# Gating layers of an eight-core decoder trunk: the projections v and z by Strassen's scheme of seven products

## The edit

In the gating layers v (in stages 1, 4 and 5) and z (in all four) are computed as 2x2 block products by Strassen's scheme: seven products of 4 matmuls for each of the blocks that took eight. For v the blocks are pairs of tiles of 512 channels and the two halves of the positions; two chunks with their partners, here called a pair, make 14 products. For z they are the two channel blocks of a group and the two position halves; the seven products of a group are interleaved with its u (4 x 8 matmuls, as before) and its mixed v. The sums of weights and hidden states and the sums of products go to VectorE, two copies for each set of seven to ScalarE; of v, VectorE now takes a part of the copies to SBUF. v lies where y is written later, there are four gate buffers in place of two, and a fifth weight buffer takes one tile of v and one of the output projection.

The diff, cut to its core:

```diff
...
+                    self.weight_sums(s, "v", nq)
+                    n0, n1 = 2 * nq, 2 * nq + 1
+                    for nb in (n0, n1):
+                        self.load((s, "v", nb), GSLOT if nb == 2 else None)
...
+                        for nq in range(2):
+                            A11, A12 = halves(wait_tile((s, "v", 2 * nq)))
+                            A21, A22 = halves(wait_tile((s, "v", 2 * nq + 1)))
+
+                            def product(part, tc, left, right, fresh):
+                                b, _ = N.psum[s, part, "v", nq, tc]
+                                for k in range(4):
+                                    i = e.matmul(banks[b][:, :], lhsT=left[:, k, tc * 128:(tc + 1) * 128], rhs=right[:, k, :], start=(fresh and k == 0), stop=(k == 3), skip_group_check=True)
                                 i.then_inc(full[b], 1)
...
+                            def m2(tc):
+                                product("a2", tc, hq[1][0], A12, False)
+
+                            def m7(tc):
+                                wait_emptied((s, "b1", "v", nq, tc))
+                                e.wait_ge(wsum_vec, N.wsum[s, "v", nq, 2])
+                                product("b2", tc, hsum[2], vsum[2], False)
+
+                            def m3(tc):
+                                e.wait_ge(wsum_vec, N.wsum[s, "v", nq, 3])
+                                product("c", tc, hq[1][1], vsum[3], False)
...
+                            def m4(tc):
+                                wait_emptied((s, "b2", "v", nq, tc))
+                                product("b3", tc, hsum[3], A22, False)
+
+                            for t0 in (0, 2):
+                                m1(t0)
+                                m5(t0)
+                                m1(t0 + 1)
+                                m5(t0 + 1)
+                                m6(t0)
+                                m2(t0)
+                                m6(t0 + 1)
+                                m7(t0)
+                                m2(t0 + 1)
+                                m3(t0)
+                                m7(t0 + 1)
+                                m4(t0)
+                                m3(t0 + 1)
+                                m4(t0 + 1)
...
+                    for g in range(8):
+                        wait_tile((s, "uz", g))
+                        W = uz_tile(s, g)
+                        Z11, Z12, Z21, Z22 = (W[:, jj, 1, 4 * kh:4 * kh + 4, :] for jj in range(2) for kh in range(2))
+                        S = zsum[g % 2]
...
                             for q in range(4):
                                 tc = tb * 4 + q
-                                i = e.matmul(banks[b][:, q * 128:(q + 1) * 128], lhsT=v_sb[:, tc, j * 128:(j + 1) * 128], rhs=wsTs[g % 2][:, tc, :], start=True, stop=True)
+                                i = e.matmul(banks[b][:, q * 128:(q + 1) * 128], lhsT=y_sb[:, j, tc * 128:(tc + 1) * 128], rhs=wsTs[g % 2][:, tc, :], start=True, stop=True)
                             i.then_inc(full[b], 1)
...
+                        bank_for((s, "a1", "z", g))
+                        product("a1", Z11, hq[0][0], True)
+                        bank_for((s, "e", "z", g))
+                        e.wait_ge(wsum_vec, N.wsum[s, "z", g, 0])
+                        product("e", S[:, 0], hsum[0], True)
+                        u_group(0, 0)
+                        wait_emptied((s, "a1", "z", g))
+                        e.wait_ge(wsum_vec, N.wsum[s, "z", g, 2])
+                        product("b1", S[:, 1], hsum[1], False)
+                        product("a2", Z12, hq[1][0], False)
+                        u_group(0, 1)
+                        e.wait_ge(wb_done, uz_count(s, g))
+                        if g == 0:
+                            wait_emptied((s, "v", 3, NTC - 1) if s == 0 else (s, "b3", "v", 1, 3))
+                        m_group(0, 0)
...
+                        wait_emptied((s, "b1", "z", g))
+                        e.wait_ge(wsum_vec, N.wsum[s, "z", g, 2])
+                        product("b2", S[:, 2], hsum[2], False)
+                        e.wait_ge(wsum_vec, N.wsum[s, "z", g, 3])
+                        product("c", S[:, 3], hq[1][1], False)
+                        m_group(0, 1)
+                        u_group(1, 0)
+                        wait_emptied((s, "b2", "z", g))
+                        product("b3", Z22, hsum[3], False)
+                        m_group(1, 0)
+                        u_group(1, 1)
+                        m_group(1, 1)
...
+                        def seed(tc):
+                            a = wait_full((s, "a1", "v", nq, tc))
+                            b, n = N.psum[s, "b1", "v", nq, tc]
+                            e.wait_ge(emptied[b], n - 1)
+                            e.activation(out=banks[b][:, :], in_=banks[a][:, :], func=AF.Copy).then_inc(emptied[a], 1)
+
+                        def fifth(tc, before):
+                            b = wait_full((s, "e", "v", nq, tc))
+                            if before:
+                                e.wait_ge(copied_v, N.copied[(s,) + before])
+                            e.activation(out=tm[tc % 2][:, :], in_=banks[b][:, :], func=AF.Copy).then_inc(emptied[b], 1)
+
+                        def output_11(tc):
+                            b = wait_full((s, "a2", "v", nq, tc))
+                            square_v(s, n0, tc, banks[b][:, :])
+                            copy_v(n0, tc, b)
+
+                        for t0 in (0, 2):
+                            t1 = t0 + 1
+                            for tc in (t0, t1):
+                                seed(tc)
+                                fifth(tc, (n1, tc + 2) if t0 else (n1 - 2, tc + 6) if nq else None)
+                            output_11(t0)
+                            wait_emptied((s, "b2", "v", nq, t0))
+                            square_v(s, n1, t0 + 4, tm[0][:, :])
+                            output_11(t1)
+                            b = wait_full((s, "c", "v", nq, t0))
+                            square_v(s, n0, t0 + 4, banks[b][:, :])
+                            wait_emptied((s, "b2", "v", nq, t1))
+                            square_v(s, n1, t1 + 4, tm[1][:, :])
+                            b = wait_full((s, "b3", "v", nq, t0))
+                            square_v(s, n1, t0, banks[b][:, :])
+                            b = wait_full((s, "c", "v", nq, t1))
+                            square_v(s, n0, t1 + 4, banks[b][:, :])
+                            b = wait_full((s, "b3", "v", nq, t1))
+                            square_v(s, n1, t1, banks[b][:, :])
...
+                        a = wait_full((s, "a1", "z", g))
+                        b, n = N.psum[s, "b1", "z", g]
+                        e.wait_ge(emptied[b], n - 1)
+                        e.activation(out=banks[b][:, :], in_=banks[a][:, :], func=AF.Copy).then_inc(emptied[a], 1)
+                        b = wait_full((s, "e", "z", g))
+                        e.activation(out=tm[0][:, :], in_=banks[b][:, :], func=AF.Copy).then_inc(emptied[b], 1)
+                        b = wait_full((s, "a2", "z", g))
+                        silu(0, 0, banks[b][:, :]).then_inc(emptied[b], 1)
+                        next_square(0)
+                        b = wait_full((s, "c", "z", g))
+                        silu(0, 1, banks[b][:, :]).then_inc(emptied[b], 1)
+                        wait_emptied((s, "b2", "z", g))
+                        silu(1, 1, tm[0][:, :]).then_inc(silu22_done, 1)
+                        next_square(1)
+                        b = wait_full((s, "b3", "z", g))
+                        silu(1, 0, banks[b][:, :]).then_inc(emptied[b], 1)
...
+            def v_weight_sum(sx, nq, i):
...
+                if i == 0:
+                    e.wait_ge(w_in[slot1][0], m1)
+                    e.tensor_tensor(out=vsum[0], in0=A21, in1=A22, op=ALU.add).then_inc(wsum_vec, 1)
+                elif i == 1:
+                    e.wait_ge(w_in[slot][0], m)
+                    e.wait_ge(wsum_vec, N.wsum[sx, "v", nq, 0])
+                    e.tensor_tensor(out=vsum[1], in0=vsum[0], in1=A11, op=ALU.subtract).then_inc(wsum_vec, 1)
...
+            def z_weight_sums(sx, g):
...
+                e.tensor_tensor(out=S[:, 0], in0=Z21, in1=Z22, op=ALU.add).then_inc(wsum_vec, 1)
+                e.tensor_tensor(out=S[:, 2], in0=Z11, in1=Z21, op=ALU.subtract).then_inc(wsum_vec, 1)
+                e.wait_ge(wsum_vec, N.wsum[sx, "z", g, 0])
+                e.tensor_tensor(out=S[:, 1], in0=S[:, 0], in1=Z11, op=ALU.subtract).then_inc(wsum_vec, 1)
+                e.wait_ge(wsum_vec, N.wsum[sx, "z", g, 2])
+                e.tensor_tensor(out=S[:, 3], in0=Z12, in1=S[:, 1], op=ALU.subtract).then_inc(wsum_vec, 1)
...
+                    for nq in range(2 if s else 0):
...
+                        def output_22(tc):
+                            b = wait_full((s, "b2", "v", nq, tc))
```

(205 more changed lines are left out.)

254 lines of the change are left out of this document (163 added, 91 removed).

## The computation

```python
def mixer_a(h, w_in, v_norm_g, w_s, b_s, w_out):
    b, s, _ = h.shape
    u, v, z = jnp.split(h @ w_in, 3, axis=-1)            # each (b, s, D_INNER = 2048)
    v = rmsnorm(v, v_norm_g)
    vc = v.reshape(b, s // CHUNK, CHUNK, A_GROUPS, D_INNER // A_GROUPS)   # CHUNK 128, 8 groups
    ws = jnp.where(causal[None], w_s, jnp.zeros((), w_s.dtype))
    mixed = jnp.einsum("gts,bnsgc->bntgc", ws, vc)
    mixed = mixed + jnp.transpose(b_s)[None, None, :, :, None]
    mixed = mixed.reshape(b, s, D_INNER)
    y = u * mixed * jax.nn.silu(z)
    return y @ w_out
# x = x + mixer(rmsnorm(x, norm_g[i]), ...) for i in 0..3; mixer_b (layers 1, 3) is a gated short convolution
```

## Where the time went without the edit

| | before |
|---|---|
| time, median of 3 runs | 1956.1 us (1953.57 to 2005.31) |
| the profiled execution's own time; its span | 1954.59 us; 1952.8 us |
| granted TensorE clock, cores | 0.997 to 0.999 |
| busy: TensorE, VectorE, ScalarE, GpSimd | 1923.5 us (98%), 1317.9 us (67%), 722.3 us (37%), 84.8 us (4%) |
| chain of work that ended last | TensorE 97%, issue 1%, ScalarE 1%, VectorE 1% |
| all waits of TensorE for another engine that the profile lists | nine groups, 12.5 us in all |
| weight sum of 1024 bf16 elements, VectorE (convolution stages) | 0.681 us each |

### Its profile

How to read it: one execution, slowest core, us unless ns; L and a number is a source line. 1 busy time by engine, 2 the same in 40 slices (tenths; PEclk the granted TensorE clock), 3 DMA queues, 4 the chain that set the end, 5 groups by cost and what they waited for, 6 DMA issues and landing times.

```text
span 1952.8 us, 29403 instructions; the slowest of 8 cores (1950.4 to 1952.8 us)
## 1 busy us (share of the span) xinstructions
PE 1923.5 (98%) x9305; PEld 906.7 (46%) x9484; DVE 1317.9 (67%) x1845; ACT 722.3 (37%) x1358; POOL 84.8 (4%) x164
## 2 busy tenths in 40 slices
PE   8999999999999999999999999999999999999997
PEld 4444444444444444444444444444444444444446
DVE  4276614666999868998604654066679998699975
ACT  6632164112544315444163112711134443344432
POOL 0000000000000000000000000000000000000000
PEclk9999999999999999999999999999999999999999
DMA  8743343444444444444434334334344444345572
GB/s 175 173 80 73 67 85 65 80 91 76 85 88 89 88 76 87 87 87 87 84 68 78 75 65 87 65 70 82 67 84 87 87 87 87 71 88 109 110 142 87
DMA packets 40498, 171.91 MB, mean 88 GB/s; under 512 B 3104, under 2 KB 19616, under 8 KB 23712
## 3 DMA queue, kind: packets, MB, share of 16 engines
q0 software_dynamic: 23040, 151.01, 42.4%
q1 hardware_dynamic: 17312, 19.03, 3.1%
HBM read 312.63 MB, written 8.39 MB: 164 GB/s over the span
## 4 chain that ended last, share of the span: by engine, by line
PE 97%; issue 1%; ACT 1%; DVE 1%; DMA 0%; DVEq 0%; SPq 0%; ACTq 0%
PE bank L464 39%; PE bank L438 22%; PE bank L533 17%; PE bank L347 11%; PE bank L526 2%; PE bank L565 2%; PE bank L448 1%; DMA cst_sb<-cst 0%; PE bank L558 0%; PE bank L369 0%; ACT v_sb L619 0%; DVE x_sb L800 0%; PE bank L354 0%; DVE y_sb L825 0%; ACT conv L618 0%
## 5 line engine op out<-in xcount | busy, mean ns | idle before, releaser
L438 PE MATMUL bank<-hT,wslot 128*128 128x512 bf16 x1996 | 456.3, 379 | 2.7
L464 PE MATMUL bank<-v_sb 128*128 128x512 bf16 x1508 | 371.1, 379 | 3.8 <-DVE x_sb L938 1.6
L533 PE MATMUL bank<-y_sb,wslot 128*128 128x512 bf16 x1540 | 338.1, 379 | 1.5
L438 PEld LDWEIGHTS bank<-hT,wslot 128*128 128x128 bf16 x2048 | 194.9, 98 | 212.9 <-issue 0.3
L464 PE MATMUL bank<-hT,wslot 128*128 128x512 bf16 x1000 | 260.4, 379 | 1.3
L533 PEld LDWEIGHTS bank<-y_sb,wslot 128*128 128x128 bf16 x1568 | 153.2, 98 | 185.2
L464 PEld LDWEIGHTS bank<-v_sb 128*128 128x128 bf16 x1536 | 149.2, 98 | 185.0 <-issue 6.4
L676 ACT ACTIVATE gate<-bank 128x512 f32<-128x512 f32 x128 | 76.3, 597 | 363.0 <-PE bank L438 349.8
L852 DVE TENSOR_TENSOR gate<-bank,gate 128x512 f32<-128x512 f32 x128 | 88.5, 691 | 151.5 <-PE bank L438 144.6
L604 ACT ACTIVATE sq<-x_sb 128x512 f32<-128x512 f32 (+1 forms) x126 | 77.7, 617 | 297.8 <-DVE x_sb L938 272.2
L718 ACT ACTIVATE gate<-bank 128x512 f32<-128x512 f32 x128 | 76.5, 598 | 291.0 <-PE bank L464 291.0
(11 more groups left out here) (85 smaller groups left out, 2016.5 us busy)
## 6 DMA issues: line engine op xcount, KB each, us to landing
wslot<-wt POOLq DMA_DIRECT2D x127, 1024.0 KB, 8.8
wslot<-wt POOLq DMA_DIRECT2D x32, 512.0 KB, 8.2
x_sb<-x SPq DMA_DIRECT2D x8, 1024.0 KB, 15.8
out<-x_sb SPq DMA_DIRECT2D x9, 512.0 KB, 12.3
out<-x_sb SPq DMA_DIRECT2D x14, 256.0 KB, 2.3
wsb_sb<-wsb SPq DMA_DIRECT2D x2, 1024.0 KB, 9.1
v_sb<-wt POOLq DMA_DIRECT2D x1, 1024.0 KB, 18.5
cst_sb<-cst SPq DMA_DIRECT2D x1, 148.0 KB, 9.2
```

The lines of the kernel that those rows point to most:

```text
L438: i = e.matmul(banks[b][:, :], lhsT=W[:, jj, mi, k, :], rhs=hT[:, k, t0:t0 + TB], start=(k == 0), stop=(k == KD - 1))
L464: i = e.matmul(banks[b][:, :], lhsT=left[:, u, k, :], rhs=right[:, k, :], start=(fresh and k == 0), stop=(k == 3), skip_group_check=True)
L533: i = e.matmul(banks[b][:, :], lhsT=W[:, dd, c, :], rhs=y_sb[:, c, tb * TB:(tb + 1) * TB], start=(c == 0), stop=(c == KI - 1))
```

## Forecast, written ahead of the run

The prediction took TensorE, busy 98% of the span, to bound every gating stage. From 1954.6 us it took 48.4 for removed matmuls and added 12, 6 and 4 for waits: 1928 us, range 1913 to 1944.

## Timing with the edit

Change in run time: -1.7%.

The changed kernel takes 1921.6 us against 1954.6 us: a ratio of 0.9831, 95% interval 0.9818 to 0.9844, or 33 us less. It is faster, and within 2%. In some executions of every kernel the cores of a die show a lower granted clock and the time is longer; the ratios leave these out, and the times are medians that they hardly move, except where two executions are named.

A forecast was written before the change was run, and what follows sets the result against it.

The forecast's parts named there:

- Matmuls removed count in full unless new waits take their place, 48.4 us: Gating stages: 32 matmuls of v in each of three stages and 32 of z in four, 224 in all, save 48.4 us.
- The chunks of v go in pairs, and in each the last product waits for a serial chain through both other engines, 12 us in all: In v, VectorE empties the partner's seventh after 5.0 us and five handovers, against TensorE's 4.3; about 1 us in 12 pairs.
- Behind v, ScalarE's backlog and a table load hold up z by 2 us in three stages, 6: End of v: ScalarE, two or three squares behind, loads a table (1.28 us) before seeding z's third kind of product; 6 us.
- In stage 0 VectorE has more work than TensorE, 4 us: z of stage 0: three more adds on VectorE do not fit beside TensorE's near 14 us a group; 4 us put.
- It could end slower, if VectorE fell behind by 2 us in all 32 groups of z: z loops: VectorE, near full, falls behind beside the waits of v, 1928 + 60 = 1988 us; slower had 0.03.

## Review

### Why the prediction was right

The forecast was 1928 us, 1913 to 1944, and within 2%; the kernel takes 1921.6 us, 33 us less than before. The main cause is that TensorE bounded the gating stages and lost 224 matmuls of 0.2158 us, 48.3 us. Of the missing 15 us, 11.2 hang on one place in VectorE's list for v, where an add that frees a bank for TensorE stood behind a copy that waits for ScalarE: with these two instructions exchanged and nothing else changed the kernel took 1910.3 us. The forecast had the mechanism; its terms for what is lost were all too large, 22 us in sum where the same places lost about 15 (9.5, 4.1 and 1.6).

- *Matmuls removed count in full unless new waits take their place, 48.4 us.* Right. 224 at 0.2158 us are 48.3, and with the two instructions exchanged and ScalarE's table for the root of v loaded during the output projection the kernel took 1908.9 us, 46.4 less than the kernel before beside it (some 1.3 of it from a wait in a convolution layer that went away, see below). With v computed plainly and z alone by seven products it took 1929.8 us, 24.8 less than before, out of 27.6 us of matmuls.
- *The chunks of v go in pairs, and in each the last product waits for a serial chain through both other engines, 12 us in all.* The mechanism was right, the term too large. Each of the 12 waits was named in the trace, 7.6 us in all and about 9.5 with the 0.16 us by which each is longer than listed. v of stage 5 took 51.4 us, and 48.3 us with the add put ahead of the copy. The exchange took the kernel from 1921.6 to 1910.3 us with VectorE's work unchanged (31 us busy in that v either way), so the loss was the order and not the load. What was mis-sized is the length of the chain: it was summed from mean durations, 5.0 us and five handovers, but from its first add to the last product it measured 4.74 us with the handovers, since instructions that follow each other on one engine start before the one ahead has ended. VectorE's copy and add, of 0.69 us each by their means:
```profile
1237.03 0.69 DVE L1085 CAST y_sb<-bank 128x512 bf16<-128x512 f32 x1 [2.08 <-ACT conv L743]
1237.64 0.68 DVE L1078 TENSOR_TENSOR tm<-bank,tm 128x512 f32<-128x512 f32 x1
```
They start 0.61 us apart. The Trainium skill, "Vector Engine (DVE) Microarchitecture Reference", section 5.2, gives 1.0417 ns a column and about 75 ns an instruction once the queue overlaps, which for 512 columns is an estimate of 0.61 us: the trace agrees.
- *Behind v, ScalarE's backlog and a table load hold up z by 2 us in three stages, 6.* Right in kind, too large: three waits of 3.6 us in all, about 4.1 with what is not listed. The table load of 1.28 us stands there in two of the three stages only, and there the wait was 1.64 us; in stage 1, where the table loaded last was already the right one, it was 0.36. Part of the backlog was made by the same place in VectorE's list: with the two instructions exchanged 2.0 us were left, and with the table loaded during the output projection, too, the waits were gone and the kernel took 1908.9 us. Loaded at the start of v instead, without the exchange, the table saved 2.5 us ahead of z and cost 1.2 us ahead of v's first product that needs ScalarE, and the time, 1920.6 us, did not tell. The Trainium skill, "ScalarE: Activation LUTs", "What ACT_TABLE_LOAD costs", gives 1283 ns for the load and some 1380 more for a drain at each switch. The trace shows the 1283 ns, and the logarithm starts within 0.02 us of its end; no drain of that length is in the chain, so a sum with it would have been 1.4 us too long in each of the two stages.
- *In stage 0 VectorE has more work than TensorE, 4 us.* This step failed. VectorE was busy 98.0 of 113.3 us in that loop and TensorE waited 0.9 us in it; the loop lost 1.6 us of the 6.9. A group of z had been summed at 12.5 us of VectorE and was 11.5 (92.0 us in the 8 groups of stage 5), since its instructions overlap in the same way; its weight sums took 0.42 us each, where 0.35 had been put.
- *It could end slower, if VectorE fell behind by 2 us in all 32 groups of z* (64 us, where the forecast added 60). It did not: outside stage 0 the waits of the z loops are those at their start.

By stages, stage 0 lost 1.9 us of its 6.9, and the stages with both parts by seven products 4.4, 5.3 and 5.4 us of their 13.8. The waits of v and ahead of z account for about 13.6 of these 17. Of the rest, some 0.5 us a stage and stage 0's, stage 5 shows three starts of products in z's loop that are 0.13 to 0.18 us late, too short for the profile to list as waits; what they wait for was not traced. Against it, a wait of 1.6 us at the start of the second convolution layer, seen on several cores before, is absent after, and that stage is 1.3 us shorter; why, was not tried. That this and the untraced rest nearly cancel is luck.

### What to carry to other kernels

Where products hand banks to one another through two other engines, low busy shares do not show that these engines cost nothing: follow the chain from the last product back through each engine's list in order, and put first the instruction that frees a bank, ahead of any that waits for another engine. Here VectorE and ScalarE were busy 61% and 62% of v, and exchanging two instructions was worth 11 us of 1921: the matmuls taken out of v gave 19.5 us in place of 8.2. When a cost on a chain is moved, look for it at its new place before concluding from an unchanged time that it was harmless.

### What the runs showed of the hardware

Mean durations of short VectorE and ScalarE instructions overlap in a full list: VectorE's of 0.69 us started 0.61 us apart, and ScalarE's square, copy and next square of a pair, with their accumulator reads, took 1.73 us in the timeline where the means sum to 2.16. The first and the last of these five:
```profile
1196.59 0.58 ACT L743 ACTIVATE conv<-bank 128x512 bf16<-128x512 f32 x1
...
1198.11 0.21 ACT L743 ACTIVATION_READ_ACCUMULATOR conv<-bank 128x1 f32 x1
```
A wait of TensorE cost about 0.16 us more than the idle time that the profile books: of the 0.70 us lost in a pair, 0.53 were listed. The profile gives a product of four matmuls 1.03 us where the next starts 0.86 us after it, and books as idle only what lies behind the 1.03; so the delays of 0.13 to 0.18 us in z's loop are not listed as waits.

A table load of 1.28 us ahead of the root of v shows as the difference between two stages of one run: TensorE waited 1.64 us with it and 0.36 us without.
